# Batched silus, gate products beside the output product, and bfloat16 attention weights in a hybrid decoder block

### Which function is being tuned?

```python
def conformer_conv(u_glu, dw_w, dw_b, ln_g, ln_b, w_out):
    a, gate = jnp.split(u_glu, 2, axis=-1)
    u = a * jax.nn.sigmoid(gate)
    y = lax.conv_general_dilated(u, dw_w[:, None, :], window_strides=(1,), ...) + dw_b   # 31 taps, depthwise
    y = jax.nn.silu(layer_norm(y, ln_g, ln_b))
    return y @ w_out

def stick_breaking_block(q_blk, k_pre, v_pre, q_start):
    z = jnp.einsum("bqhd,bkhd->bhqk", q_blk, k_pre) * scale          # scale = 0.125
    mask = s[None, :] < t[:, None]
    sp = jnp.where(mask, jax.nn.softplus(z), 0.0)
    r = lax.cumsum(sp, axis=3, reverse=True)
    a = jnp.exp(jnp.where(mask, z - r, -jnp.inf))
    return jnp.einsum("bhqk,bkhd->bqhd", a, v_pre)

# the layer: L = 2064, D_MODEL = 1024, 16 heads of 64
u = rms_norm(h, pre_mix_g[l]);  p = u @ w_in[l]
gates = jax.nn.sigmoid(p[..., o4:] + gate_b[l]);  g_conv, g_attn = jnp.split(gates, 2, axis=-1)
y_conv = conformer_conv(p_glu, ...)
y_attn = stick_breaking_attention(q, k, v) @ w_attn_out[l]
mix = (g_conv * y_conv + g_attn * y_attn) @ w_o[l]
h = h + rms_norm(mix, post_mix_g[l])
...   # then a dense SwiGLU block
```

### Which lines change?

Eight silus of a tile become one step of the list (before, four and four with other work between). The 32 gate products of the convolution (`gt`, f below 8) leave the layer norm and become `gc` jobs placed between the output products; their sigmoids are multiplied where they are and don't pass through DRAM. The output product is done in eight blocks (two halves of the channels, four groups of positions) instead of four, so each group of the normalised tile is loaded twice. The gates that remain have three tiles of their own. VectorE's evictions of the layer norm statistics are put off until enough keys have been scanned. For even units ScalarE also writes sigmoid(z) in bfloat16 (`be`), the running product goes to bfloat16 shifted by one key, and the weight is a product of the two. The buffers `om` are two instead of three.

```diff
@@ -86,7 +86,7 @@
 def elem_cost(el):
     if el[0] == "P":
         return piece_cost(el[1], el[2])
-    return {"LC": 0.3, "LQ": 0.3, "LS": 0.05, "GAP": 1.0}.get(el[0], 0.0)
+    return {"LC": 0.3, "LQ": 0.3, "LS": 1.0, "GAP": 1.0}.get(el[0], 0.0)
 
 
 def conv_script():
@@ -108,6 +108,8 @@
         s += nxt[:half]
         s += pieces_of(("cv", c, 0))
         s += nxt[half:]
+        if c + 1 == KC:
+            s += [("GL", 8), ("GL", 9)]
         s += pieces_of(("cv", c, 1))
         if c + 1 < KC:
             s.append(("DG", c + 1))
@@ -119,56 +121,73 @@
 
 def ln_script():
 
-    gates = [("gt", f, g) for f in range(16) for g in range(4)]
+
+    gates = [("gt", f, g) for f in range(8, 16) for g in range(4)]
 
     def gate():
+        if not gates:
+            return []
         job = gates.pop(0)
...
+    s = [("LL", 0), ("LL", 1), ("LL", 2)]
+    for _ in range(4):
+        s += gate()
     for b in range(NG + 2):
-        n = max(0, len(gates) - 3 * max(0, NG + 1 - b))
         if 2 <= b:
-            s += [("LS", b - 2, c) for c in range(4)]
-        if b < NG:
-            s += [("LC", b), ("LQ", b)]
-        s += gate() if gates else []
-        if 2 <= b:
-            s += [("LS", b - 2, c) for c in range(4, 8)]
+            s.append(("LS", b - 2))
             if b + 1 < NG:
                 s.append(("LL", b + 1))
         if b < NG:
-            s += pieces_of(("ls", b))
-        for _ in range(min(len(gates), 2 + (n > 2))):
-            s += gate()
+            s += [("LC", b), ("LQ", b)]
+        s += gate()
         if 1 <= b <= NG:
             s += pieces_of(("lb", b - 1))
-        s += [] if gates else [("GAP",)]
-    while gates:
-        s += gate()
+        if b % 4:
+            s += gate()
+        if b < NG:
+            s += pieces_of(("ls", b))
+        if b == NG - 1:
+            assert not gates
+            s += [("GW", f) for f in range(4)]
+        if b == NG:
+            s += [("CW", 0), ("CW", 1), ("GAP",)]
     return s
 
 
 def co_script():
 
-    s = [("CL", 0)] + [("RL", n) for n in range(4)] + [("GAP",)] * 6
-    for g in range(4):
-        for f in range(KC):
-            s += pieces_of(("co", g, f))
-        if g < 3:
...
+    s = [("CL", 0), ("CW", 2), ("CW", 3)]
+    for n in range(4):
+        s += pieces_of(("gc", n, 0))
+    for blk in range(8):
+        hh, g = blk // 4, blk % 4
+        co = [("co", g, 4 * hh + j) for j in range(4)]
+        h2, g2 = (blk + 1) // 4, (blk + 1) % 4
+        nxt = [pieces_of(("gc", 4 * h2 + j, g2)) for j in range(4)] if blk < 7 else [[]] * 4
+
+        def output(j):
+            return pieces_of(co[j]) + ([("CW", 4 + j)] if blk == 3 else [])
+
+        def gate(j):
+            return nxt[j] + ([("GW", 4 + j)] if blk == 2 else [])
+
+        s += output(0) + output(1) + gate(0) + output(2) + gate(1) + output(3)
+        if blk < 7:
+            s.append(("CL", blk + 1))
+        s += gate(2) + gate(3)
     return s
 
 
 def make_plan():
 
     plan = []
-    pend6, pend5, stores = [], [], []
+    pend6, pend5, stores, work = [], [], [], [0]
 
     def flush6():
         job = pend6.pop(0)
         waiting = [x[0] for x in stores]
-        if waiting.count("GS") > 1 or (job[0] == "cv" and "YS" in waiting):
+        if waiting.count("GS") > 1 or (job[0] == "cv" and "YS" in waiting) or job[0] == "gc":
             plan.extend(stores)
             stores.clear()
         plan.append(("E6", job))
@@ -180,17 +199,22 @@
             plan.append(("WQ", job[1] + 1))
 
     def flush5():
-        job = pend5.pop(0)
+        job = pend5.pop(0)[0]
         while job[0] == "gla" and ("gg",) + job[1:] in pend6:
+            flush6()
+        while job[0] == "co" and ("gc", job[2], job[1]) in pend6:
             flush6()
         plan.append(("E5", job))
         if job[0] == "ls":
             plan.append(("LP", job[1]))
         if job[0] == "co":
             plan.append(("TS", job))
-            n = 8 * job[1] + job[2]
-            if 1 <= n <= 28:
-                plan.append(("RL", n + 3))
+
+    def scanned(u):
+
+        work[0] += nkeys(u)
+        while pend5 and (pend5[0][0][0] not in ("ls", "lb") or work[0] - pend5[0][1] >= 1400):
+            flush5()
 
     def flush_stores():
         plan.extend(stores)
@@ -203,7 +227,7 @@
     def emit(el):
         if el[0] == "GAP":
             return
-        if el in (("LL", 0), ("CL", 0)):
+        if el in (("LL", 0), ("GW", 0), ("CW", 0), ("CL", 0)):
             while pend6:
                 flush6()
             while pend5:
@@ -219,10 +243,8 @@
             if job[0] in ("gla", "ls", "lb", "co"):
                 while pend5:
                     flush5()
-                if job[0] == "ls" and job[1]:
-                    plan.append(("LD", job[1] - 1))
-                if job == ("lb", NG - 1):
-                    plan.append(("LD", NG - 1))
+                if job[0] == "lb":
+                    plan.append(("LD", job[1]))
             else:
                 keep = 0 if job[0] == "cv" or any(j[0] == "cv" for j in pend6) else 1
                 while len(pend6) > keep:
...
@@ -333,8 +358,7 @@
             plan.extend(("CA", k) for k in CASTS[u])
         if u:
             plan.append(("SC", u - 1, 0))
-        while pend5:
-            flush5()
+            scanned(u - 1)
         while pend6:
             flush6()
         for c in range(len(ch)):
@@ -352,16 +376,16 @@
                 emit(x)
             if c == (len(ch) - 1) // 2 and u:
                 plan.append(("SC", u - 1, 1))
-                while pend5:
-                    flush5()
+                scanned(u - 1)
         if u:
             plan += [("MU", u - 1, 0), ("MU", u - 1, 1)]
-        while pend5:
-            flush5()
+            scanned(u - 1)
         if u >= 4 and u % 2 == 0:
             flush_for(("pv",), UNITS[u - 4][0])
             plan.append(("AV", u // 2 - 2))
             yv.append(u // 2 - 2)
+    while pend5:
+        flush5()
     while pend6:
         flush6()
     for k in yv:
...
@@ -483,8 +507,9 @@
     UT = 3456
     uT = sb("uT", [128, KC, L], BF16, UT)
     OM = UT + 33024
-    om = [sb("om%d" % i, [128, 2, 2072], F32, OM + 16576 * i) for i in range(3)]
+    om = [sb("om%d" % i, [128, 2, 2072], F32, OM + 16576 * i) for i in range(2)]
     BE = OM + 33280
+    be = [sb("be%d" % i, [128, 2, E], BF16, BE + 8256 * i) for i in range(2)]
     AA = BE + 16512
     aw = [sb("aw%d" % i, [128, 2, 2176], BF16, AA + 8704 * i) for i in range(3)]
     AT = AA + 26112
@@ -512,11 +537,13 @@
     yg = [sb("yg%d" % i, [128, KC, 128], F32, RG + 4096 * i) for i in range(3)]
     lnb = [sb("lnb%d" % i, [128, KC, 128], BF16, RG + 12288 + 2048 * i) for i in range(2)]
     dg = [sb("dg%d" % i, [128, 256], F32, RG + 16384 + 1024 * i) for i in range(2)]
+    sgt = [sb("sgt%d" % i, [128, 512], F32, RG + 18432 + 2048 * i) for i in range(3)]
     yst = [sb("yst%d" % i, [128, KC, 128], BF16, RG + 24576 + 2048 * i) for i in range(2)]
 
-    wco = sb("wco", [128, KC, D], BF16, RG)
-    ycs = sb("ycs", [128, KC, 512], BF16, RG + 16384)
-    gcL = [sb("gcL%d" % i, [128, 512], F32, RG + 24576 + 2048 * i) for i in range(4)]
+    wco = [sb("wco%d" % i, [128, KC, 128], BF16, RG + (4096, 6144, 0, 2048)[i]) for i in range(4)]
+    ycs = sb("ycs", [128, KC, 512], BF16, RG + 8192)
+    gcw = [sb("gcw%d" % i, [128, KC, 128], BF16, RG + (18432, 20480, 22528, 28672)[i]) for i in range(4)]
+    sgc = [sb("sgc%d" % i, [128, 512], F32, RG + (30720, 16384, 24576, 26624)[i]) for i in range(4)]
 
     wat = sb("wat", [128, KC, D], BF16, QP)
     yab = [sb("yab%d" % i, [128, KC, 512], BF16, UT + 8192 * i) for i in range(2)]
...
                     G = it[1]
                     if G == 0:
                         e.wait_ge(st_y, 32 * 16)
                     if G >= 3:
-                        e.wait_ge(silu_done, 8 * (G - 2))
+                        e.wait_ge(silu_done, G - 2)
                     src = y_d[:, 128 * G:128 * G + 128].rearrange("(c p) n -> p c n", p=128)
                     e.dma_start(out=yg[G % 3][:], in_=src).then_inc(ld_yg[G % 3], 16)
+                elif kind == "GW":
+                    f = it[1]
+                    if f == 0:
+                        for r in range(3):
+                            e.wait_ge(st_sg[r], 16 * sg_stores[r])
+                        e.wait_ge(f6_mm, mm_n[("gt", 15, 3)])
+                    if f >= 4:
+                        e.wait_ge(f6_mm, mm_n[("gc", f - 4, 3)])
+                    e.dma_start(out=gcw[f % 4][:], in_=wslab(w_in[:, 5 * D + 128 * f:5 * D + 128 * f + 128])).then_inc(ld_gcw[f % 4], 16)
+                elif kind == "CW":
+                    f = it[1]
+                    if f < 4:
+                        e.wait_ge(silu_done, NG - 2 if f < 2 else NG)
+                    else:
+                        e.wait_ge(f5_mm, mm_n[("co", 3, f - 4)])
+                    e.dma_start(out=wco[f % 4][:], in_=wslab(w_conv_out[:, 128 * f:128 * f + 128])).then_inc(ld_wco[f % 4], 16)
```

(175 more changed lines are left out.)

37 lines of the change are left out of this document (15 added, 22 removed).

### What did one profiled run look like?

How to read it: one execution, slowest core, us unless ns; L and a number is a source line. 1 busy time by engine, 2 the same in 40 slices (tenths; PEclk the granted TensorE clock), 3 DMA queues, 4 the chain that set the end, 5 groups by cost and what they waited for, 6 DMA issues and landing times.

```text
span 2155.3 us, 29265 instructions; the slowest of 8 cores (2097.8 to 2155.3 us)
## 1 busy us (share of the span) xinstructions
PE 1544.9 (72%) x10334; PEld 717.4 (33%) x10472; DVE 1255.4 (58%) x961; ACT 804.4 (37%) x1173; POOL 223.3 (10%) x341
## 2 busy tenths in 40 slices
PE   3676887888868755665565444545488999998998
PEld 2333343433433422233223111222233444443443
DVE  2896997888978755675665554775342233232212
ACT  4542343433424457766877710210012122122111
POOL 3201001000010111111102110100011110010000
PEclk9677998999989976887778676877799999999999
DMA  6467989787796786579656479988877534244230
GB/s 146 97 99 86 135 140 132 112 119 105 128 131 94 133 138 129 115 118 145 122 114 120 99 168 116 149 215 203 292 202 219 167 147 156 88 157 166 80 136 39
DMA packets 487485, 294.18 MB, mean 136 GB/s; under 512 B 401952, under 2 KB 438944, under 8 KB 479152
## 3 DMA queue, kind: packets, MB, share of 16 engines
q1 hardware_dynamic: 353920, 199.49, 41.4%
q0 software_dynamic: 93744, 59.25, 19.3%
q10 hardware_dynamic: 39680, 33.57, 5.7%
HBM read 200.50 MB, written 63.96 MB: 123 GB/s over the span
## 4 chain that ended last, share of the span: by engine, by line
PE 46%; DMA 16%; issue 12%; DVE 10%; ACT 10%; SPq 5%; ACTq 1%; POOL 1%; DVEq 0%; POOLq 0%
PE pp L1426 13%; PE pp L1489 7%; PE pp L1472 7%; PE pp L1476 6%; SPq L771 4%; DMA aT<-aw 4%; PE pp L1379 3%; DVE om L1142 3%; DMA ycs<-ycs_d 3%; DVE aw L1151 3%; DMA gt_d<-sgl 2%; PE pp L1316 2%; DMA h<-x 2%; PE pp L1448 2%; ACT L1071 2%
## 5 line engine op out<-in xcount | busy, mean ns | idle before, releaser
L1142 DVE TENSOR_TENSOR_SCAN om<-om,ones 128x144 f32<-128x144 f32 (+15 forms) x256 | 617.3, 2443 | 102.6 <-ACT om L978 102.3
L978 ACT ACTIVATE om<-pp 128x832 f32<-128x832 f32 (+12 forms) x352 | 294.2, 840 | 591.9 <-PE pp L1316 346.2
L1151 DVE TENSOR_TENSOR aw<-om 128x144 bf16<-128x144 f32 (+15 forms) x256 | 321.1, 1295 | 16.5 <-DMA aT<-aw 16.4
L1426 PE MATMUL pp<-uT,gaw 128*128 128x512 bf16 x486 | 157.7, 471 | 71.7 <-ACT sgl L1012 47.6
L1265 DVE TENSOR_TENSOR hT<-pp,sl 128x512 bf16<-128x512 f32 x88 | 60.2, 690 | 238.4 <-PE pp L1476 207.6
L1472 PE MATMUL pp<-u2T,wsl 128*128 128x512 bf16 x688 | 174.1, 396 | 32.6 <-DVE hT L1265 28.0
L1426 PE MATMUL pp<-uT,wq 128*128 128x512 bf16 (+1 forms) x550 | 142.9, 403 | 51.1 <-ACT sgl L1012 15.8
L1426 PE MATMUL pp<-uT,wsl 128*128 128x512 bf16 (+1 forms) x618 | 136.9, 361 | 49.5 <-DVE ubf L1182 19.6
L1476 PE MATMUL pp<-u2T,wsl 128*128 128x512 bf16 x690 | 168.3, 384 | 0.7
L1316 PE MATMUL pp<-kp,qp 64*128 64x416 bf16 (+12 forms) x704 | 131.3, 375 | 43.6 <-ACT om L978 43.6
L1426 PE MATMUL pp<-ycs,wco 128*128 128x512 bf16 x247 | 76.0, 450 | 111.0 <-DMA ycs<-ycs_d 70.6
(11 more groups left out here) (102 smaller groups left out, 1615.4 us busy)
## 6 DMA issues: line engine op xcount, KB each, us to landing
wsl<-wffin_bf SPq DMA_DIRECT2D x44, 1024.0 KB, 4.9
gt_d<-sgl ACTq DMA_DIRECT2D x64, 256.0 KB, 3.1
wsl<-wo_bf SPq DMA_DIRECT2D x16, 1024.0 KB, 7.0
wffin_bf<-w_ffn_in POOLq DMA_DIRECT2D x22, 512.0 KB, 13.9
xt<-x SPq DMA_DIRECT2D x16, 512.0 KB, 7.1
y_d<-ys ACTq DMA_DIRECT2D x32, 256.0 KB, 5.1
yg<-y_d POOLq DMA_DIRECT2D x16, 512.0 KB, 5.7
gcL<-gt_d POOLq DMA_DIRECT2D x32, 256.0 KB, 4.9
```

The costliest lines, as they stand in the source:

```text
L978: e.activation(out=om[s][:, :, b + off:b + off + w], in_=ppv(n % 2)[:, :, 0:w], func=AF.Sigmoid, scale=-0.125).then_inc(om_done, 1)
L1142: e.tensor_tensor_scan(out=keys, data0=keys, data1=ones1[:, 0:1].to_broadcast([128, n]), initial=1.0, op0=ALU.mult, op1=ALU.mult).then_inc ...
L1151: e.tensor_tensor(out=aw[u % 3][:, h, b:E], in0=om[u % 3][:, h, b + 1:E + 1], in1=om[u % 3][:, h, b:E], op=ALU.subtract).then_inc(mu_done, 1)
L1426: ins = e.matmul(bank(bb)[:, :n], w[:, kc, ws], src[:, kc, us], start=kc == 0, stop=kc == KC - 1)
```

### How long did it take before?

| | |
|---|---|
| time, median of 3 runs | 2144.12 us (2136.66 to 2190.68) |
| the profiled execution | 2156.81 us, span 2155.3 us on the slowest core |
| spans of the 8 cores | 2097.8 to 2155.3 us |
| busy TensorE / VectorE / ScalarE | 1544.9 / 1255.4 / 804.4 us |
| running products, L1142, VectorE | x256, 617.3 us, mean 2443 ns |
| sigmoids of the scores, L978, ScalarE | x352, 294.2 us, mean 840 ns |
| weights, L1151, VectorE | x256, 321.1 us, mean 1295 ns |

### What happened to the run time?

Change in run time: -6.4%.

| | before | after |
|---|---|---|
| median | 2140.39 us (2136.08 to 2190.68, 4 runs) | 1998.08 us (1994.97 to 2013.45, 4 runs) |
| ratio, 95% interval | | 0.9356 (0.929 to 0.9421) |
| the profiled execution | 2156.81 us | 2013.45 us |

The kernel is 142 us faster by the medians, 138 by the ratio. On both sides the profile is of the slowest core, and the one after is the slowest of its four runs, so as an estimate stretches of single profiles are good to some 10 us.

The account below looks back on a forecast made before the run. VectorE was taken as nearly full beside the convolution (140 of 150 us), the layer norm as bound by ScalarE's order and what queues behind it; 45 + 30 + 25 = 100, less some 10, from 2144: about 2055 us, range 1990 to 2120.

Parts of the forecast that it names:

- the silus: Layer norm: silus eight at a time, 58 fewer table loads, 74 us of ScalarE; second sigmoid returns 37 us; no term in sum.
- the first term: New order of layer norm and output product: 75 us saved, 45 from gate sigmoid waits and 30 from normalised tile waits.
- The step that failed by size: TensorE's waits: about 45 of 63.3 us for gate sigmoids and 30 of 70.6 us for the normalised tile saved.
- The step that failed by sign: bfloat16 products: 83 us less VectorE, about 25 us showing where it is nearly full, beside the convolution.
- the lost buffer: Two buffers of sigmoids instead of three let ScalarE run only one unit ahead: some 10 us lost.
- The loss named as the other side: Extra 147 us of sigmoids and lost buffer delay score products and convolution: 75 us cost, about 2200 us; slower by over 2% 0.07.

### Why was the prediction right, and where it was not?

The forecast was faster, 2055 us, in a range of 1990 to 2120. The kernel takes 1998.08 us, inside the range near its low end: a gain of 142 us where 90 were summed. The sum had 75 us for the new order, nothing for the silus and 15 for the bfloat16 products with their buffers. The runs show about 133, 39 and -30 us. Three terms missed, and two of the misses, the silus and the bfloat16 products, cancelled each other almost wholly. That is luck. What is left of the 52 us by which the gain exceeds the sum is the 58 us by which the first term was too small.

**The main cause is the new order of the layer norm and the output product.** It moved half of the gate products, and with them attention units, out of the layer norm and beside the output product. Two kernels that differ in this order alone, both with the silus in one run and without bfloat16 products, took 2104 us on average with the old order (2096.72 to 2117.47) and 1971 us with the new one (1965.56 to 1981.47): 133 us of the 142. In their profiles the layer norm fell from 445 to 303 us. The output product stayed as long, 224 and 226 us, though it took in 61 us more of TensorE's work and 54 us more of VectorE's, and the convolution stretch grew from 730 to 747 us. With the old order those 224 us had TensorE busy for 113 and VectorE for 148, and TensorE waited 50.0 us for loads of the normalised tile and 38.1 us for the multiplication of its only bank. With the new one these waits were 16.0 and 17.9 us, and the stretch was granted a clock of 0.93 instead of 0.74. Over both stretches TensorE idled 154 us instead of 277.

**The step that failed by size** priced this move by the waits that it would fill: 45 us for gate sigmoids and 30 us for the normalised tile. Both waits fell: TensorE's wait for gate sigmoids from 63.3 to 11.1 us, the one for the tile from 70.6 to 31.2 us. But with the silus alone in one run they already stood at 38.6 and 50.0 us, so part of the fall belongs to the silus. What was not counted is that the gate products are work as well. TensorE lost 78 us of busy time in the layer norm, 58 of them gate products, and ScalarE lost 42 us. Other waits of the layer norm changed little. With the silus alone in one run TensorE waited 57.1 us there for the layer norm's copies and 15.5 us for its squares, 72.6 us in all. With the new order as well it waited 43.2 us for VectorE's diagonal and 14.6 us for the scaled tile in their place. The sum should have been made from the length of the stretches and what each could still take in.

**The silus** were counted as 58 table loads fewer in the layer norm, and this gain was then left out of the sum, being set half against the second sigmoid and for the rest at no price. That step failed too. In all, 106 loads became 34. Put alone on the kernel before, the silus in one run gave 39 us, ratio 0.9818 (0.9726 to 0.9909). With the silus taken apart again in the kernel after, it took 2047.2 us, 40 to 49 us more. A load took 1283 ns on average in every row of every run. The Trainium skill states the same duration (ScalarE: Activation LUTs, What ACT_TABLE_LOAD costs), and the trace agrees.

**The step that failed by sign** was the 25 us from the bfloat16 products, less 10 us for the lost buffer. The first half of it was right: the product takes 722 ns against 1296, and VectorE was busy 73 us less. The Trainium skill says that a product of two bfloat16 tiles packs two elements into each read and gives two results a cycle (VectorE: DVE Perf Modes, Mode 2×_1P); the trace agrees in kind, with 44% less time on average. But without this part the kernel takes 1969.3 us, 29 us less than the 1998.1 us with it (37 by the ratios), and put alone on the kernel before the part makes it slower, ratio 1.0082 (1.0036 to 1.0128). What it costs is seen in the traces with and without it. ScalarE is busy 832.8 against 707.5 us. VectorE is busy 1182.3 against 1251.8 us, but its running products waited 87 us for ScalarE's sigmoids (42.5 and 44.9) against 33.7, so 54 of the 70 us came back as waiting. The gain was looked for while the convolution runs, from the 150 us in which VectorE was busy for 140. Over that whole stretch of the kernel before it was busy 592 of 726 us. With the part alone the stretch ended at 722 us instead of 726, no more than single profiles scatter, and the layer norm grew from 506 to 524 us. In the kernel after every stretch is longer than in the one without the part: by 18, 13 and 12 us for the convolution, the layer norm and the output product.

**The loss named as the other side** did happen, but small. It said that the second sigmoid and the lost buffer make ScalarE hold back the rest, at 75 us of cost; the part cost 29 to 37. Its own sum did not come out either: 75 us of cost against 75 us of gains left would give about 2144 us, not the 2200 that it named. How the loss divides is known roughly. With two buffers but one sigmoid the mean core took 1968 us, with three buffers 1956, and in the kernel after 1983: some 12 us for the buffer and 15 for the second sigmoid.

**What was not the cause:** with VectorE's evictions taken at once as before, the ratio was 0.9386 (0.9282 to 0.949), which holds the 0.9356 of the kernel after; deferring them is worth 29 us at most. Within the new order, the moved gate products, their way past DRAM, the third tile for gates and the order of the layer norm's steps were not run apart. That the moved work carries most of it is argued from the busy times above and not shown by a run of its own. For the third tile the traces give an estimate: ScalarE's wait for gate stores was 36.8 us with two tiles and the silus in one run, and 6.8 with three, so some 30 us at most.

### What carries over to other kernels?

Where engines walk one list in order, find the stretch in which the busiest engine is well below full (here the output product, TensorE 113 and VectorE 148 of 224 us) and move work there. Here the order that did so left that stretch at 226 us and took 142 us off the crowded one, more than the 78 us of TensorE's work that left it. Price such a move by the busy time of every engine that it takes out of the crowded stretch, beside the waits that it fills. A cheaper operation on one engine that is paid for with work and a buffer of the engine ahead of it, as here 70 us of VectorE for 125 us of ScalarE, has to be measured alone: it lost some 30 us, hidden inside a change that gained 142.

### What did the runs show of the hardware?

In this kernel a switch of ScalarE's tables costs its 1283 ns and next to nothing more. From ScalarE's timeline before, with a silu on either side of a score sigmoid and a gate sigmoid (columns: start, duration):

```profile
900.49 0.88 ACT L1071 ACTIVATE yst<-yg,pvec 128x128 bf16<-128x128 f32 x2
901.38 1.28 ACT L978 ACT_TABLE_LOAD   x1
902.68 0.81 ACT L978 ACTIVATE om<-pp 128x768 f32<-128x768 f32 x1
903.38 0.68 ACT L1012 ACTIVATE sgl<-pp,pvec 128x512 f32<-128x512 f32 x1
904.08 1.28 ACT L1071 ACT_TABLE_LOAD   x1
905.38 0.49 ACT L1071 ACTIVATE yst<-yg,pvec 128x128 bf16<-128x128 f32 x1
```

The load begins 0.01 us after the silus end, and the next sigmoid starts 1.30 us after the load began. The Trainium skill adds 1380 ns for a drain to each switch, 2.66 us in all (ScalarE: Activation LUTs, What ACT_TABLE_LOAD costs); this timeline has no room for it, and the measurement decides. The granted clock was higher in the stretches in which TensorE was busier: 0.74 with TensorE busy 113 of 224 us, 0.79 with 201 of 303, and 0.93 with 174 of 226.
